# Opening of a transformer kernel: modulation pieces by channel block, two convolution groups begun block by block

**Profiler page.** The page is one execution under the profiler, slowest core; times in us unless marked ns, Lnnn a source line. Parts: engine busy times, 40 slices in busy tenths (PEclk is TensorE's granted clock), DMA queues, the critical chain, the costliest instruction groups (busy, mean ns, idle before and its releaser), DMA issues. The chain is left out here.

```text
span 3991.9 us, 41873 instructions
## 1 busy us (share of the span) xinstructions
PE 3755.2 (94%) x16120; PEld 1715.9 (43%) x16120; DVE 2659.3 (67%) x3495; ACT 915.0 (23%) x1758; POOL 622.1 (16%) x471
## 2 busy tenths in 40 slices
PE   7999987999998999995999999899988999999998
PEld 3444442333333444442333333444576444444443
DVE  6878777888884787876788888355543343334676
ACT  2254321111112224422111121242342100000000
POOL 1000312111111000042111111000120022222541
PEclk9999998999999999997999999999999999999999
DMA  8210258999986601056899997311011111111454
GB/s 308 81 43 1 91 206 324 355 348 357 350 337 206 220 0 43 1 191 261 340 351 343 353 350 291 90 37 32 12 46 65 42 42 42 42 43 52 175 202 166
DMA packets 187092, 682.50 MB, mean 171 GB/s; under 512 B 16784, under 2 KB 80912, under 8 KB 137744
## 3 DMA queue, kind: packets, MB, share of 16 engines
q1 hardware_dynamic: 177392, 646.27, 43.3%
q0 software_dynamic: 9504, 33.56, 3.4%
HBM read 637.83 MB, written 41.94 MB: 170 GB/s over the span
## 5 line engine op out<-in xcount | busy, mean ns | idle before, releaser
L2023 PE MATMUL ps<-w_raw,h_act 128*64 128x512 f32 x2048 | 450.9, 592 | 1.3 <-ACT h_act L2141 1.3
L2078 PE MATMUL ps<-w_down,h_act 128*128 128x512 f32 x960 | 417.2, 592 | 0.6 <-DVE h_act L2263 0.6
L2023 PE MATMUL ps<-w_t,h_act 128*64 128x512 f32 x1536 | 342.0, 594 | 0.0
L3757 PE MATMUL ps<-h_act,arena_two 128*128 128x512 f32 x704 | 313.2, 592 | 1.8 <-ACT h_act L462 1.0
L1000 DVE SCALAR_TENSOR_TENSOR y<-y,par_one 128x1024 f32<-128x1024 f32 x240 | 307.5, 1281 | 3.1
L2078 PEld LDWEIGHTS ps<-w_down,h_act 128*128 128x128 f32 x960 | 180.1, 190 | 217.6 <-issue 215.2
L2023 PEld LDWEIGHTS ps<-w_raw,h_act 128*64 128x64 f32 x2048 | 147.5, 137 | 291.4 <-issue 289.8
L3757 PE MATMUL ps<-arena_two 128*128 128x512 f32 x528 | 237.4, 592 | 0.0
L2599 PE MATMUL ps<-h_act,arena_two 128*128 128x512 f32 x544 | 235.1, 592 | 1.3 <-DVE h_act L473 1.0
L660 PE MATMUL ps<-h_act,arena_a 128*128 128x512 f32 x512 | 224.1, 598 | 9.2 <-ACT h_act L462 5.2
L1997 POOL DMA_INDIRECT x_rows<-h_act,idx x30 | 136.8, 4560 | 573.3 <-DVE h_act L2309 573.3
(11 more groups left out here) (527 smaller groups left out, 5898.0 us busy)
## 6 DMA issues: line engine op xcount, KB each, us to landing
w_raw<-in_w_gate SPq DMA_DIRECT2D x128, 1024.0 KB, 7.6
w_raw<-in_w_up SPq DMA_DIRECT2D x128, 1024.0 KB, 10.3
w_down<-in_w_down SPq DMA_DIRECT2D x128, 1024.0 KB, 8.0
arena_two<-in_ffn_w_down SPq DMA_DIRECT2D x44, 1024.0 KB, 4.9
arena_two<-in_ffn_w_up SPq DMA_DIRECT2D x22, 1024.0 KB, 5.1
arena_b<-in_w_ada SPq DMA_DIRECT2D x32, 512.0 KB, 5.4
arena_two<-in_w_in SPq DMA_DIRECT2D x21, 512.0 KB, 4.0
arena_two<-x_rows SPq DMA_DIRECT2D x20, 512.0 KB, 7.3
```

The costliest lines, as they stand in the source:

```text
L2023: last = nc.tensor.matmul(out[w * TOK:(w + 1) * TOK, :], left[:, k, :], right[:, w, k, :], start=begins and k == 0, stop=k == KH1 - 1, ski ...
L2078: last = nc.tensor.matmul(ps[:, 4 + i, :], hidT[:, k * P:(k + 1) * P], down[:, c, k % 2, i * HALF:(i + 1) * HALF], start=(k == 0), stop=(k ...
L3757: last = nc.tensor.matmul(ps[:, q % 8, :], left[:, k, :], right[k], start=k == 0, stop=k == KH - 1)
```

**Old kernel.**

- time, median of 3 runs: 3987.83 us (3986.89 to 3991.48)
- span of the profiled execution: 3991.9 us
- TensorE busy: 3755.2 us (94%)
- VectorE busy: 2659.3 us (67%)
- ScalarE busy: 915.0 us (23%)
- GpSimd busy: 622.1 us (16%)

**Reference program.**

```python
mod = jnp.einsum('bd,dk->bk', c_act, w_ada[l]) + b_ada[l]
shift1, scale1, gate1, shift2, scale2, gate2 = [m[:, None, :] for m in jnp.split(mod, N_MOD, axis=-1)]
h = rms_norm(x, norm1_g[l]) * (1.0 + scale1) + shift1
proj = jnp.einsum('bsd,dk->bsk', h, w_in[l])
c_q, c_kv = proj[..., :o1], proj[..., o1:o2]
k_rope = proj[..., o2:o3]
conv_u = proj[..., o3:]
...
y = a * jax.nn.sigmoid(g)          # a, g: the halves of conv_u
y = lax.conv_general_dilated(...)  # 31 taps, each channel by itself
```

**Patch.** The sixteen pieces of the first block are loaded and added by channel block (shift of block k, scale of block k, then block k+1). GpSimd makes bias, gain and shift of a block as soon as its two pieces are added. The first four rows are scaled ahead of the pieces, and the rows of the second half one by one between pieces. ScalarE alone keeps all eight blocks of the first half, each when its gain is there, and squares a row of the second half after each of the last four. TensorE gives each block to the products of two convolution groups (`conv(0)` and `conv(1)`, gate and value, four accumulators) as it comes, then turns the second half, and runs both groups on it. The weights of the convolution groups are laid out on the host as separate 128-column matrices (4 KB a partition in a row), the latent ones as one; two groups are loaded among the pieces. The condition row is copied by VectorE. GpSimd's angles still wait for `kept_dve` to reach 4; VectorE now adds to it only in the second half. The second block (l=1) keeps its order and takes the new layout.

```diff
+    def piece(self, n):
+        if self.by_block:
+            k, i = divmod(n, len(self.rows))
+            return i, k
+        return divmod(n, KD)
...
+SECOND_ROWS_BEFORE = {8: 4, 10: 5, 12: 6, 14: 7}
+SECOND_ROWS_BEHIND = {10: 4, 12: 5, 14: 6, 15: 7}
+FIRST_WEIGHTS_BEFORE = {2: 0, 4: 1}
...
+    def sync(self, sp, rows, weights):
         core, a, mod = self.core, self.a, self.mod
         sp.dma_start(self.craw, a["cT"]).then_inc(self.c_loaded, 16)
-        sp.dma_start(core.con[:], a["con"]).then_inc(self.pos_loaded, 16)
+        sp.dma_start(core.con[:], a["con"]).then_inc(self.con_loaded, 16)
+        sp.dma_start(core.one[:], a["par_one"][0]).then_inc(self.one_loaded, 16)
+        rows(range(4))
+        for n in range(mod.n_pieces):
+            if n in SECOND_ROWS_BEFORE:
+                rows([SECOND_ROWS_BEFORE[n]])
+            if n in FIRST_WEIGHTS_BEFORE:
+                weights(FIRST_WEIGHTS_BEFORE[n])
+            mod.load(sp, n)
         sp.dma_start(self.posi[:], a["pos"]).then_inc(self.pos_loaded, 16)
-        first_rows()
-        sp.dma_start(core.one[:], a["par_one"][0]).then_inc(self.loaded, 16)
-        sp.dma_start(core.two[:], a["par_two"]).then_inc(self.loaded, 16)
-        for n in range(mod.n_pieces):
-            mod.load(sp, n)
+        sp.dma_start(core.two[:], a["par_two"]).then_inc(self.two_loaded, 16)
...
-        act.wait_ge(self.c_spread, 1)
-        nc.scalar.activation(core.c_row[:], flat(core.ps[:, 0:2, :]), ACT.Copy).then_inc(self.c_kept, 1)
...
+    def gains(self, pool):
+        core, added = self.core, self.mod.added
+        nc = core.nc
+        pool.wait_ge(self.one_loaded, 16)
+        bias, g = core.p1("b_ada", 0, P, 2 * KD), core.p1("norm1_g", 0, P, KD)
+        nc.gpsimd.tensor_tensor(self.base[:], bias[:, KD:], g, ALU.mult).then_inc(self.before, 1)
+        pool.wait_ge(self.before, 1)
+        nc.gpsimd.tensor_tensor(self.base[:], self.base[:], g, ALU.add).then_inc(self.before, 1)
+        pool.wait_ge(self.before, 2)
+        for k in range(KD):
+            shift, scale, gain = core.mods[:, 0, k:k + 1], core.mods[:, 0, KD + k:KD + k + 1], core.gain[:, k:k + 1]
+            pool.wait_ge(added, 2 * (k + 1))
+            nc.gpsimd.tensor_tensor(gain, scale, g[:, k:k + 1], ALU.mult).then_inc(self.before, 1)
+            nc.gpsimd.tensor_tensor(shift, shift, bias[:, k:k + 1], ALU.add).then_inc(self.gained, 1)
+            pool.wait_ge(self.before, k + 3)
+            nc.gpsimd.tensor_tensor(gain, gain, self.base[:, k:k + 1], ALU.add).then_inc(self.gained, 1)
...
     def vector(self, dve, scale):
         core, mod = self.core, self.mod
+        dve.wait_ge(self.c_spread, 1)
+        core.nc.vector.tensor_copy(core.c_row[:], flat(core.ps[:, 0:2, :])).then_inc(self.c_kept, 1)
+        for t in range(4):
+            scale(t)
         dve.wait_ge(self.c_kept, 1)
-        for m in range(mod.n_pieces):
-            mod.add(dve, m)
-            if FIRST_ROW_AT <= m < FIRST_ROW_AT + 4:
-                scale(m - FIRST_ROW_AT)
-        dve.wait_ge(self.loaded, 32)
-        dve.wait_ge(mod.added, mod.n_pieces)
-        add_bias(core, 0, 0, 2).then_inc(self.biased, 1)
-        dve.wait_ge(self.biased, 1)
+        for n in range(mod.n_pieces):
+            mod.add(dve, n)
+            if n in SECOND_ROWS_BEHIND:
+                scale(SECOND_ROWS_BEHIND[n])
...
+OPENING_BANKS = (0, 2, 4, 6, 1, 3, 5, 7)
...
-        self.w_in = self.a[:, 0:KD * IN1].rearrange("p (k n) -> p k n", k=KD)
+        self.w_conv = self.a[:, 0:2 * KC * KD * P].rearrange("p (j k n) -> p j k n", j=2 * KC, k=KD)
+        self.w_lat = self.a[:, 2 * KC * KD * P:KD * IN1].rearrange("p (k n) -> p k n", k=KD)
...
+def load_conv(sp, ar, a, l, j, sems):
+    for i in (2 * j, 2 * j + 1):
+        sp.dma_start(ar.w_conv[:, i], a["w_conv"][l, i]).then_inc(sems[j], 16)
...
+                    opening.sync(sp, lambda which: load_rows(sp, ar, x_in, entry, which), lambda j: load_conv(sp, ar, a, l, j, w_conv))
+                    load_later(sp, core, ar, a, l, entry, 2)
+                else:
+                    load_rows(sp, ar, x_in, entry, range(4))
+                    load_conv(sp, ar, a, l, 0, w_conv)
+                    load_rows(sp, ar, x_in, entry, range(4, QT))
+                    load_later(sp, core, ar, a, l, entry, 1)
...
+                    opening.gains(pool)
                     pool.wait_ge(kept_dve, 4)
                     opening.gpsimd(pool)
...
+                def first_products():
+                    for k in range(KD):
+                        pe.wait_ge(kept_act, k + 1)
+                        if k == 0:
+                            pe.wait_ge(w_c0, 32)
+                        elif k == 2:
+                            pe.wait_ge(w_c1, 32)
+                        for n in range(min(k + 1, 4)):
+                            for had in range(KD):
+                                if had == k or (n == k and had < k):
+                                    conv_step(n, OPENING_BANKS[n], 0, had)
+                def turn_second_half():
+                    pe.wait_ge(normed, QT)
+                    for k in range(KD):
+                        if k >= 4:
+                            pe.wait_ge(kept_dve if k % 2 else kept_act, (k - 4) // 2 + 1 + (0 if k % 2 else KD))
+                        for i in range(4):
+                            last = nc.tensor.transpose(ps[:, OPENING_BANKS[4 + k % 4], i * P:(i + 1) * P], x[:, 4 + i, k * P:(k + 1) * P],
+                                                       core.c("ident", P))
+                        last.then_inc(turned, 1)
...
+                    turn_rows(core, pe, x, normed, turned, OPENING_BANKS)
+                    first_products()
+                    turn_second_half()
+                    pe.wait_ge(kept_act, KD + 4)
+                    pe.wait_ge(kept_dve, 4)
+                    conv(0, (1,), 0, 2)
+                    conv(1, (1,), 4, 6)
...
+                    for k in range(KD):
+                        act.wait_ge(turned, k + 1)
+                        act.wait_ge(opening.gained, 2 * (k + 1))
+                        keep_turned(0, k, OPENING_BANKS[k])
+                        if k >= 4:
+                            square_and_root(k)
+                    for k in range(0, KD, 2):
+                        act.wait_ge(turned, KD + k + 1)
+                        keep_turned(1, k, OPENING_BANKS[4 + k % 4])
...
+                if opening is not None:
+                    for k in range(1, KD, 2):
+                        dve.wait_ge(turned, KD + k + 1)
+                        nc.vector.tensor_scalar(h[:, k, HALF:], ps[:, OPENING_BANKS[4 + k % 4], :], core.gain[:, k:k + 1], core.mod[:, k:k + 1],
+                                                ALU.mult, ALU.add).then_inc(kept_dve, 1)
...
+            places = [ar.c[:, at:at + D] for at in (S, 2 * S, 11 * HALF, 13 * HALF, 15 * HALF)] + [ar.y[:, i, PAD:PAD + S] for i in (1, 2, 3)]
+            first = Modulation(core, a, [(0, 0), (0, 1)], places, [], together.take(*["first_" + n for n in Modulation.names(8)]), by_block=True)
...
+    by_k = np.asarray(v["w_in"]).reshape(DEPTH, KD, P, IN1).transpose(0, 2, 1, 3)
+    a["w_lat"] = by_k[:, :, :, 0:LAT]
+    a["w_conv"] = by_k[:, :, :, LAT:].reshape(DEPTH, P, KD, 2, KC, P)[:, :, :, ::-1].transpose(0, 4, 3, 1, 2, 5).reshape(DEPTH, 2 * KC, P, KD, P)
```

More of the change, by code:

```diff
@@ L197, with __init__ @@
     COLUMNS = (0, 1, 3, 4)
-    def __init__(self, core, a, rows, slots, accs, sems):
+    def __init__(self, core, a, rows, slots, accs, sems, by_block=False):
         self.core, self.nc, self.a = core, core.nc, a
-        self.rows, self.slots, self.accs = rows, slots, accs
+        self.rows, self.slots, self.accs, self.by_block = rows, slots, accs, by_block
         self.gates = [i for i, (b, v) in enumerate(rows) if v in self.GATES]
@@ L220, in load @@
     def load(self, sp, n):
-        i, k = divmod(n, KD)
+        i, k = self.piece(n)
         (b, v), s = self.rows[i], n % len(self.slots)
@@ L282, in spread_condition @@
     return last
-FIRST_ROW_AT = 8
+SECOND_ROWS_BEFORE = {8: 4, 10: 5, 12: 6, 14: 7}
+SECOND_ROWS_BEHIND = {10: 4, 12: 5, 14: 6, 15: 7}
+FIRST_WEIGHTS_BEFORE = {2: 0, 4: 1}
 class Opening:
-    NAMES = ["o_loaded", "c_loaded", "pos_loaded", "c_ready", "o_spread", "o_kept", "o_biased", "angle", "angles_ready", "o_tabled"]
+    NAMES = ["one_loaded", "two_loaded", "c_loaded", "con_loaded", "pos_loaded", "c_ready", "o_spread", "o_kept", "o_before", "o_gained", "angle", "angles_ready", "o_tabled"]
     def __init__(self, core, a, mod, held, room, turns, sems):
@@ L295, in __init__ @@
         self.core, self.a, self.mod = core, a, mod
-        (self.loaded, self.c_loaded, self.pos_loaded, self.c_ready, self.c_spread, self.c_kept, self.biased,
+        (self.one_loaded, self.two_loaded, self.c_loaded, self.con_loaded, self.pos_loaded, self.c_ready, self.c_spread, self.c_kept, self.before, self.gained,
```

(106 more changed lines are left out.)

**Estimate beforehand.** VectorE, working almost without a gap from gate(0), was taken to hold back TensorE's third latent tile. Terms +1.7, +2.5 and about 1 us made 5 us slower: 3993 us, range 3984 to 4001 (same 0.64, slower 0.28).

**Outcome.** The kernel needs nearly the same time, 0.16% more.

| | before | after |
|---|---|---|
| time, median of 20 runs each on the same chip | 3991.62 us (3986.38 to 3996.01) | 3997.64 us (3988.97 to 4004.66) |
| ratio, 95% interval | | 1.0016 (1.0009 to 1.0022) |
| span of the profiled execution | 3991.9 us | 3995.7 us |

The kernel became 6.0 us slower.

What follows compares the result with a forecast made beforehand.

Steps and rivals of the forecast that it cites:

- The first products in time, the second half not earlier: First block's start on TensorE: first products done at 52 to 55 us, second half of tokens begun at 57 to 60.
- the forecast's loop of adds, gain, keep and scaling: Per late block: two adds 2.45 us, gain 0.5, keep 0.8, square and root 1.5, row scaling 1.0; last keep near 48.5.
- GpSimd's angles late: Angles wait for VectorE's fourth keep, start near 57.5 us, take 17; gate(0) starts near 78.5 instead of 72.26.
- The forecast's strongest way to the other side: Angles do not hold gate(0) back and VectorE's chain starts 3 to 5 us earlier: 3981 us; faster had chance 0.08.
- VectorE then sets the latents: VectorE scales latent tile 0 near 112.5 us, not 108.25; TensorE's third latent tile starts near 113.5, not 111.8.
- The lower clock: After TensorE's standstill of some 16 us before the third latent tile, a lower granted clock adds 2.5 us.
- the late start: Third latent tile on TensorE: 1.7 us later than before, plus about 1 us that the sum added for a late start.
- The rest shifts with it: Kernel behind the changed part: all of it shifts by the same loss, 5 us.
- The layout of the weights: Second block (l=1): it did not wait for weights before, so the new layout gives nothing.

**Why the prediction was right.**

The main cause of the measured 6 us: GpSimd's angles for the rotary tables kept waiting for VectorE's fourth keep (the fourth block of `h` that VectorE writes), and the change moved that keep from the first half of the tokens (39.4 us) to the second (59.1 us). VectorE starts behind these angles and works in program order, with 26 convolution taps and modulation pieces ahead of the latent tiles. So TensorE, which had gained 12.7 us, stood still for 15.9 us in one wait for VectorE. Of the loss, 4.73 us stand at the end of the changed part.

- **The first products in time, the second half not earlier.** Forecast: last block kept near 48.5, second half begun at 57 to 60, groups finished near 85. Measured: 48.87 (start of the keep), 59.19 and 86.7. What held the second half was not this last block, though, as the forecast's loop of adds, gain, keep and scaling has it: the last row was scaled at 52.0, while TensorE, which had worked without a gap since 28.71, still had products until 54.5.
- **GpSimd's angles late.** Forecast: from 57.5, 17 us long, and behind them gate(0), VectorE's sigmoid product of the first convolution group, near 78.5 instead of 72.26. Measured: 59.11 to 76.19, gate(0) at 79.94. It is shown from both sides: with that one wait taken out of the changed kernel, gate(0) started at 73.27 and the time was 3991.87 us against 3994.19 for the kernel before (ratio 0.9994, 0.9985 to 1.0002); with the same delay put alone into the kernel before, it was 3.4 us slower (1.0011, 1.0003 to 1.0020). The forecast's strongest way to the other side, a chain of VectorE that starts 3 to 5 us earlier, did not come even without the delay: gate(0) then waited 4.25 us for TensorE.
- **VectorE then sets the latents.** TensorE's third latent tile needs that VectorE has scaled tile 0. Forecast: latent tile 0 scaled near 112.5, the third tile on TensorE near 113.5 after 16 us of standing still. Measured: 113.69, 115.50 and 15.9 us. Of the 2.0 us by which the third tile came late, 1.2 are tile 0, since gate(0) was 1.4 us past the forecast. The other 0.8 us lie in the step from there to the third tile, 1.8 us where the forecast had 1.0. With nine of VectorE's taps and pieces moved from ahead of the latent tiles to between them, and GpSimd's wait taken out as above, the third tile started at 100.00 without a wait and the kernel took 3980.10 us against 3993.17 (0.9970, 0.9958 to 0.9983). So TensorE's lead was real and was lost to VectorE's order.
- **The lower clock.** Forecast 2.5 us; measured 1.04 us in this trace (7.22 us for the tile, 6.18 at full clock), and 0.36 us more in the three small products ahead of it, which the 3.69 below includes. The term was too large, the late start (1.7 us, and about 1 more that the sum added for it; 3.69 measured) too small, and the two errors nearly cancel: 4.73 us when the changed part is over, 5 forecast. That the sum is this close is in part luck. The clock's term is not a steady one either: the same tile took 7.22 us behind a wait of 15.9 us, 7.23 behind one of 9.4 with GpSimd's wait taken out, and 8.35 behind one of 6.8 when six of VectorE's taps were shortened besides.
- **The rest shifts with it.** By the medians 6.0 us, in the pair of profiles 3.8. The offset between these two profiles does not stay at 4.73: the same TensorE instructions lie 3.5 us later at 300 to 500 us, 0.9 later from 690 on, 0.2 at 2860 and 3.8 at the end. Part of that is drops of the granted clock in stages where TensorE is little used, which fall differently in the two executions: the mean granted clock was 0.83 before and 0.91 after in 560 to 580 us, 1.00 and 0.98 in 2860 to 2960. Code that is the same drifts as far: the kernel before with six of VectorE's taps shortened was 1.52 us later than the kernel before at the end of this part, 2.5 earlier at 2600 us and 2.6 later at the end. Which share of the median's 6.0 us lies behind the changed part is not settled; 4.7 us are within the interval of 3.6 to 8.8.
- **The layout of the weights.** Forecast to give nothing in the second block (l=1). TensorE's instructions lie 0.87 us later than before just ahead of that block and 0.66 us later in it, a difference of 0.2 us; the layout was not tried alone.

**What to carry to other kernels.**

When work of one engine is moved, look for every other engine that counts on its semaphore: a wait on a count ("the fourth keep") keeps its number and changes its meaning when the order of the increments does. And a lead gained on one engine is worth only what the next in-order engine lets through: follow the first wait in which the two meet, and move that engine's filler work behind it. Here that, together with GpSimd's wait taken out, made the kernel 12 us faster than before the change, where the change as it stood made it 6 us slower.

**What was not expected of the hardware.**

GpSimd's one-column operations for gain and shift take 0.19 us, but not beside VectorE's pieces. Timeline of the changed kernel:

```profile
25.22 1.22 DVE L247 SCALAR_TENSOR_TENSOR y<-y,c_row 128x1024 f32<-128x1024 f32 x1
25.25 1.24 POOL L360 TENSOR_TENSOR gain<-mod,par_one 128x1 f32<-128x1 f32 x1 [4.64 <-DVE y L247]
26.45 0.19 POOL L361 TENSOR_TENSOR mod<-mod,par_one 128x1 f32<-128x1 f32 x1
26.51 1.23 DVE L247 SCALAR_TENSOR_TENSOR y<-y,c_row 128x1024 f32<-128x1024 f32 x1
26.59 1.19 POOL L363 TENSOR_TENSOR gain<-gain,gain_base 128x1 f32<-128x1 f32 x1
```

An operation that begins just behind the start of a 1.22 us VectorE operation with two inputs in SBUF ends just after it, six times its own length. The Trainium skill ("SBUF — State Buffer", section "SBUF: two separate sides") calls the port pair of the two engines "an exclusive lock, not a bandwidth split"; the trace agrees, 1.24 and 1.19 us against 0.19. Here it made the gain of the third channel block late by 2.0 us. TensorE waited for that block until 28.71 and then worked without a gap until it had turned the second half, so a part of these 2.0 us may lie in the start of the second half. An estimate: the last block was kept at 49.65, and its products, eight records of 0.43 us, could have ended at 53.1 instead of 54.5, so at most 1.4 us. No run tried it.

The clock can also be low behind a short wait: with the angles alone put late in the kernel before, a 2.34 us wait of TensorE for VectorE was followed by products of 5.37 us, at a granted clock of 0.67 in 155 to 160, where the same wait in the kernel before was followed by 3.67, at 1.00:

```profile
152.37 3.67 PE L258 MATMUL ps<-arena_b,con 128*128 128x512 f32 x8 [2.34 <-DVE arena_c L1040]
```

In the second transformer block the same wait was followed by 5.37 us in the kernel before as well.
